# Convolution gates, latent norm and the experts' sum regrouped in a two-block network kernel

### What is the reference?

```python
def expert_block(args):                       # first block, a token's two experts are added with their gates
    xb, e = args
    a = jax.nn.silu(xb @ w1[e]) * (xb @ w3[e])
    return a @ w2[e]
...
y = jnp.zeros((n + 1, d), h.dtype).at[row_tok].add(yb * row_gate[:, None].astype(h.dtype))
...
for layer in range(DEPTH_2):                  # second block
    hx = rmsnorm(x, g_pre[layer]) * (1.0 + scale_x) + shift_x
    hc = rmsnorm(ctx, g_pre[layer]) * (1.0 + scale_c) + shift_c
...
cq_x, ckv_x, kr_x, gate_x = jnp.split(hx @ w_in, split_at, axis=-1)        # latent attention
q = (rmsnorm(cq, g_q) @ w_q).reshape(bb, m, A_HEADS, A_NOPE + A_ROPE)
kv = (rmsnorm(ckv, g_kv) @ w_kv).reshape(bb, m, A_HEADS, A_NOPE + A_VDIM)
...
z = v                                                                      # convolution
for o in range(C_ORDER):
    z = gx[o] * bidir_long_conv(z, filt[:, 0, o], filt[:, 1, o], filt_bias[o])
return (z * jax.nn.silu(gate)) @ w_out
```

### Which lines change?

The convolution keeps four buffers of each factor; GpSimd multiplies `g1` by `gate` ahead, and VectorE multiplies the bank once by that product. In latent attention the squares of the latents are taken while the rope columns are formed, and the normed latents are turned between the units of the gate columns, with two banks of the projection; the norm stage is gone, and tokens are projected with the context first. The stage of the flag, the sum of the experts and the norm ahead of layer 0 become one: SyncE waits for the scatters, the two weight groups of layer 0 are loaded behind the rows, context tiles are normed first, and the last two tiles of x are left to the projection that follows.

```diff
-def load_ahead(sp, w, r):
+def load_ahead(sp, w, r, in_use=None):
 
     Stage.loaded_ahead = min(2, r.groups)
     for g in range(Stage.loaded_ahead):
+        if in_use is not None:
+            sp.wait_ge(*in_use[g])
         load_group(sp, w, g, r, g)
...
+        if latent is not None:
+            latent.begin(st, main[-2:], [(s_out[u], n) for u, n in enumerate(plan[2][2])], consts)
+
...
+                if latent is not None and ended is not None:
+                    ended(ranges.index(r))
+
+        def beside_latent(r, g):
+
+            return latent is not None and r is ranges[-1] and isinstance(g, int)
 
...
-                        if opens(r, g) and u == turn_at:
-                            normed.turn_on_tensor(pe, 0)
+                        if opens(r, g) and 0 <= u - turn_at < len(last_tiles):
+                            normed.turn_on_tensor(pe, u - turn_at)
+                        if beside_latent(r, g):
+                            latent.turn_on_tensor(pe, g * len(r.units) + u)
...
+                def ended(i):
+                    if i == 1:
+                        latent.squares_on_scalar(act, nc.scalar)
+                    elif i == 2:
+                        latent.norm_on_scalar(act, nc.scalar)
+                each(act, body, ended)
...
+class LatentNorm:
+
+
+    def __init__(self, parts, scratch):
+        self.parts = parts
+        self.squares = [scratch[:, e * A_QR:(e + 1) * A_QR] for e in range(2)]
+        self.tiles = [(q, t) for q, part in enumerate(parts) for t in range(part.tiles)]
+        self.blocks = [(q, c, first, n) for q, part in enumerate(parts)
+                       for first, n in ((0, XT), (XT, part.tiles - XT)) if n for c in range(part.width // P)]
+
+    def begin(self, st, banks, written, consts):
+
+        n = len(self.tiles)
+        self.banks, self.written, self.consts = banks, written, consts
+        self.sums, self.root, self.inv = (st.sb(f"latent_{k}", [P, n]) for k in ("sums", "root", "inv"))
+        self.s_sq = st.sems("latent_squared", 2)
+        self.s_mean = st.sem("latent_mean_ready")
+        self.s_root = st.sem("latent_root_ready")
+        self.s_inv = st.sem("latent_inverse_ready")
+        self.s_normed = st.sems("latent_normed", 2)
+        self.s_turned = st.sem("latent_turned")
+        self.s_copied = st.sems("latent_copied", 2)
+
+    def rows_of(self, k):
+
+        q, t = self.tiles[k]
+        return self.parts[q].x[:, t, 0:self.parts[q].width]
+
+    def rows_written(self, eng):
+
+        for s, count in self.written:
+            eng.wait_ge(s, count)
+
+    def squares_on_scalar(self, act, scalar):
+
+        self.rows_written(act)
+        for k in range(0, len(self.tiles), 2):
+            if k:
+                act.wait_ge(self.s_sq[0], k // 2)
+            scalar.activation(self.squares[0][:, 0:self.parts[self.tiles[k][0]].width], self.rows_of(k), ACT.Square,
+                              accum_out=self.sums[:, k:k + 1]).then_inc(self.s_sq[0], 1)
+
+    def squares_on_vector(self, dve, vector):
+
+        self.rows_written(dve)
+        for k in range(1, len(self.tiles), 2):
+            if k > 1:
+                dve.wait_ge(self.s_sq[1], k // 2)
+            x = self.rows_of(k)
+            vector.tensor_tensor_reduce(out=self.squares[1][:, 0:self.parts[self.tiles[k][0]].width], in0=x, in1=x,
+                                        scale=1.0, scalar=0.0, op0=ALU.mult, op1=ALU.add,
+                                        accum_out=self.sums[:, k:k + 1]).then_inc(self.s_sq[1], 1)
+        n = len(self.tiles)
+        dve.wait_ge(self.s_sq[0], (n + 1) // 2)
+        dve.wait_ge(self.s_sq[1], n // 2)
+        at = 0
+        for part in self.parts:
+            cols = self.sums[:, at:at + part.tiles]
+            vector.tensor_scalar(cols, cols, 1.0 / part.width, None, ALU.mult).then_inc(self.s_mean, 1)
+            at += part.tiles
+
+    def norm_on_scalar(self, act, scalar):
+
+        act.wait_ge(self.s_mean, len(self.parts))
+        scalar.activation(self.root[:], self.sums[:], ACT.Sqrt, bias=self.consts["eps"][:]).then_inc(self.s_root, 1)
+        act.wait_ge(self.s_inv, 1)
+        for k in range(0, len(self.tiles), 2):
+            x = self.rows_of(k)
+            scalar.activation(x, x, ACT.Copy, scale=self.inv[:, k:k + 1]).then_inc(self.s_normed[0], 1)
+
+    def norm_on_vector(self, dve, vector):
+
+        dve.wait_ge(self.s_root, 1)
+        vector.reciprocal(self.inv[:], self.root[:]).then_inc(self.s_inv, 1)
+        dve.wait_ge(self.s_inv, 1)
+        for k in range(1, len(self.tiles), 2):
+            x = self.rows_of(k)
+            vector.tensor_scalar(x, x, self.inv[:, k:k + 1], None, ALU.mult).then_inc(self.s_normed[1], 1)
+
+    def turn_on_tensor(self, pe, i):
+
+        for m in range(2 * i, min(2 * i + 2, len(self.blocks))):
+            q, c, first, n = self.blocks[m]
+            if m == 0:
+                for e in range(2):
+                    pe.wait_ge(self.s_normed[e], (len(self.tiles) + 1 - e) // 2)
+            pe.wait_ge(self.s_copied[m % 2], m // 2)
+            for t in range(n):
+                mm = pe.transpose(self.banks[m % 2][:, t * P:(t + 1) * P],
+                                  self.parts[q].x[:, first + t, c * P:(c + 1) * P], self.consts["identity"][:])
+            mm.then_inc(self.s_turned, 1)
+
+    def copy(self, eng, i, e, copy):
+
+        m = 2 * i + e
+        if m < len(self.blocks):
+            q, c, first, n = self.blocks[m]
+            part = self.parts[q]
+            at = part.at + first * P
+            eng.wait_ge(self.s_turned, m + 1)
+            copy(part.out_T[:, c, at:at + n * P], self.banks[e][:, 0:n * P], part.scale(c)).then_inc(self.s_copied[e], 1)
+
+    def copy_on_scalar(self, act, scalar, i):
+
+        self.copy(act, i, 0, lambda dst, src, gain: scalar.activation(dst, src, ACT.Copy, scale=gain))
+
+    def copy_on_vector(self, dve, vector, i):
+
+        self.copy(dve, i, 1, lambda dst, src, gain: vector.tensor_scalar(dst, src, gain, None, ALU.mult))
+
+
+LEFT_TILES = 2
...
                 for tile, src in tiles:
-                    sp.dma_start(tile, src).then_inc(s_tiles, 16)
-                load_ahead(sp, consts["weights"], following)
-                sp.wait_ge(s_tiles, 16 * len(tiles))
+                    sp.dma_start(tile, src).then_inc(Stage.tiles_in, 16)
...
-                for s in range(2):
-                    pool.wait_ge(s_x[s], 16 * E // 2 + x0[s])
-                    pool.wait_ge(s_stored[s], 16 * E // 2 + stored0[s])
...
-
-def rest_stage(nc, experts, routed, slot_info, results, consts):
+    return [(s_x[s], 16 * E // 2 + x0[s]) for s in range(2)] + [(s_stored[s], 16 * E // 2 + stored0[s]) for s in range(2)]
+
+
+def rest_and_combine(nc, experts, routed, slot_info, results, consts, x_rows, passes, post_gates, following, ahead, n_tiles):
+
+
+    def passes_stored(eng):
+
+        for s, count in passes:
+            eng.wait_ge(s, count)
...
+        rows_of = [experts.arena[:, k * D:(k + 1) * D] for k in range(2 * XT)]
+        gated = PostGates(st, post_gates)
+        normed = TileNorm(st, following[:-LEFT_TILES], [st.psum(f"turned{b}", [P, BANK]) for b in range(2)], consts)
+        s_rows = st.sems("rows_in", 2 * XT)
+        s_added = st.sem("expert_added")
+        of_token = results.rearrange("(j t p h) n -> j t p (h n)", j=2, t=XT, h=2)
...
                 where_used(nc.sync, program)
+                passes_stored(sp)
+                for k in range(XT):
+                    for j in range(2):
+                        sp.dma_start(rows_of[2 * k + j], of_token[j, k]).then_inc(s_rows[2 * k + j], 16)
+                load_ahead(sp, consts["weights"], ahead)
+                gated.store(sp)
+                sp.wait_ge(Stage.tiles_in, 16 * n_tiles)
 
...
+                gated.on_tensor(pe)
+                for k in range(len(normed.tiles)):
+                    normed.turn_on_tensor(pe, k)
...
+                act.wait_ge(Stage.tiles_in, 16 * n_tiles)
+                for k in range(len(normed.tiles)):
+                    if k >= CT:
+                        act.wait_ge(s_added, 2 * (k - CT) + 2)
+                    normed.root_on_scalar(act, nc.scalar, k)
+                    normed.norm_on_scalar(act, nc.scalar, k)
+                    if k >= CT - 1:
+                        for m in range(CT) if k == CT - 1 else [k - 1] if k > CT else []:
+                            normed.copy_on_scalar(act, nc.scalar, m)
+                normed.copy_on_scalar(act, nc.scalar, len(normed.tiles) - 1)
...
+                dve.wait_ge(Stage.tiles_in, 16 * n_tiles)
+                gated.on_vector(dve, nc.vector)
+                for k in range(CT):
+                    normed.norm_on_vector(dve, nc.vector, k)
+                for k in range(CT):
+                    normed.copy_on_vector(dve, nc.vector, k)
+                for k in range(XT):
+                    for j in range(2):
+
```

(144 more changed lines are left out.)

44 lines of the change are left out of this document (23 added, 21 removed).

### What did one profiled run look like?

The page is one execution under the profiler, slowest core; times in us unless marked ns, Lnnn a source line. Parts: engine busy times, 40 slices in busy tenths (PEclk is TensorE's granted clock), DMA queues, the critical chain, the costliest instruction groups (busy, mean ns, idle before and its releaser), DMA issues. The chain is left out here.

```text
span 3282.5 us, 34715 instructions
## 1 busy us (share of the span) xinstructions
PE 3004.3 (92%) x13879; PEld 1796.3 (55%) x13879; DVE 1045.8 (32%) x2190; ACT 744.4 (23%) x1670; POOL 155.7 (5%) x256
## 2 busy tenths in 40 slices
PE   6999997999999589899999999999997685998999
PEld 3447755555454275567645666555554243464674
DVE  3441442322222120125331047333310873201242
ACT  2111551000000021234330148420001110312442
POOL 0000000011011000000000002001110001000000
PEclk9999997999999889999999999999998897999999
DMA  6665445999999811120101220012223224022200
GB/s 224 231 231 192 155 161 158 382 385 391 388 389 387 318 37 52 39 77 1 39 0 52 65 78 2 14 64 89 89 90 131 82 71 147 0 58 55 74 1 32
DMA packets 242839, 445.59 MB, mean 136 GB/s; under 512 B 26799, under 2 KB 108927, under 8 KB 239356
## 3 DMA queue, kind: packets, MB, share of 16 engines
q1 hardware_dynamic: 230678, 407.15, 35.3%
q0 software_dynamic: 9488, 22.11, 1.9%
q10 hardware_dynamic: 2518, 14.16, 1.0%
HBM read 413.20 MB, written 37.78 MB: 137 GB/s over the span
## 5 line engine op out<-in xcount | busy, mean ns | idle before, releaser
L361 PE MATMUL hyena_in_main<-hT,weight_slots 128*128 128x256 f32 (+1 forms) x1024 | 332.9, 488 | 5.0 <-PEq L1240 5.0
L361 PEld LDWEIGHTS hyena_in_main<-hT,weight_slots 128*128 128x128 f32 x1024 | 195.4, 191 | 141.7 <-issue 128.6
L2496 PE MATMUL moe_ph<-expert_weights,moe_x_T 128*64 128x256 f32 x2048 | 241.2, 389 | 15.4 <-DMA expert_weights<-w 7.4
L2496 PEld LDWEIGHTS moe_ph<-expert_weights,moe_x_T 128*64 128x64 f32 x2048 | 147.1, 140 | 124.6 <-issue 44.1
L361 PE MATMUL swa_in_main<-hT,weight_slots 128*128 128x512 f32 (+1 forms) x576 | 190.6, 491 | 5.0 <-PEq L1240 5.0
L1263 PE MATMUL post_y<-expert_weights,hT 128*128 128x512 f32 x384 | 168.1, 597 | 21.2 <-PEq L3339 20.0
L1460 PE MATMUL qkv_main<-hT,weight_slots 128*128 128x512 f32 (+1 forms) x384 | 167.8, 580 | 0.9 <-PEq L1017 0.9
L361 PE MATMUL mla_down_main<-hT,weight_slots 128*128 128x512 f32 (+1 forms) x448 | 159.3, 516 | 0.9 <-DVE expert_weights L461 0.9
L361 PEld LDWEIGHTS swa_in_main<-hT,weight_slots 128*128 128x128 f32 x576 | 110.3, 192 | 84.8 <-issue 77.7
L361 PE MATMUL mla_up_main<-expert_weights,weight_slots 128*128 128x512 f32 (+1 forms) x416 | 146.5, 511 | 2.8 <-PEq L1017 2.4
L1263 PE MATMUL post_y<-expert_weights 128*128 128x512 f32 x320 | 138.5, 593 | 1.6 <-PEq L799 1.6
(11 more groups left out here) (407 smaller groups left out, 4069.0 us busy)
## 6 DMA issues: line engine op xcount, KB each, us to landing
expert_weights<-w SPq DMA_DIRECT2D x96, 2048.0 KB, 21.4
first_w_out<-w_mod SPq DMA_DIRECT2D x12, 2048.0 KB, 8.3
expert_weights<-w_mod SPq DMA_DIRECT2D x12, 2048.0 KB
weight_slots<-w_in SPq DMA_DIRECT2D x16, 1024.0 KB
weight_slots<-c_w_in SPq DMA_DIRECT2D x16, 1024.0 KB
weight_slots<-a_w_in SPq DMA_DIRECT2D x14, 1024.0 KB
expert_weights<-scr_spectra SPq DMA_DIRECT2D x12, 1024.0 KB, 4.8
weight_slots<-b_w_in SPq DMA_DIRECT2D x10, 1024.0 KB
```

What stands on the lines that cost most here:

```text
L361: mm = pe.matmul(main[u][0:unit.rows, 0:unit.cols], lhsT, rhs, start=(c == 0), stop=(c == r.kc - 1))
L2496: mm = pe.matmul(bank[half * T:(half + 1) * T, 0:HF], x_T[:, c, :], w[:, c, half * HF:(half + 1) * HF], start=(c == 0), stop=(c == KD - 1))
```

### How long did it take before?

| what | us |
| --- | --- |
| median of three runs | 3281.36 (3276.39 to 3281.51) |
| the profiled execution, its own time | 3284.2 |
| its span in the profile | 3282.5 |
| TensorE busy | 3004.3 (92%) |
| VectorE busy | 1045.8 (32%) |
| ScalarE busy | 744.4 (23%) |
| GpSimd busy | 155.7 (5%) |
| last scatter of the expert stage, issued at | 1122.80 |

### What was predicted before the run?

The prediction took TensorE's matmuls (92% busy) as the bound and priced three idle spells: 12 + 9 + 18 = 39 us less, giving 3242 us, range 3224 to 3262.

### What happened to the run time?

The edit saved 1.3% of the run time.

The kernel takes 3239.28 us after the change (3235.97 to 3240.54, four runs), against 3281.0 before: a ratio of 0.9873, interval 0.9861 to 0.9885, or 41.7 us. The profiled execution after took 3235.97 us, with a span of 3234.3.

What follows compares the result with a forecast made beforehand.

Steps and rivals of the forecast that it cites:

- 12 us for the experts' sum: Experts to layer 0: about 24 us from row-load issue to first matmul replaces 32.3, with loads 6 us earlier; gain 12 us.
- 9 for the latent norm: Latent attention, both layers: TensorE's idle wait before the transposes goes, less 4 us of new stalls; twice 4.5, 9 us.
- 18 for the convolution: Convolution: output weights issued earlier let the projection start 13 us sooner, and about 5 us come in the half before.
- new stalls: Latent norm: squares delaying the rope columns and normed tiles not ready after the first gate unit, put at 4 us.
- the stage end when rows, weights and gate store had drained from the queue: Experts to layer 0: weights queue behind the rows, about 6 us, gate store behind them; about 24 us to first matmul.
- where 6 had been estimated: Experts to layer 0: with only SyncE waiting for the scatters, the row loads come 6 us earlier.
- where 2 had been put down: Projection of layer 0: the transposes left to it give back 2 us of the gain.
- the output weights would be issued 10 us earlier: End of the convolution: with factors made ahead, the issue of the output weights moves about 10 us earlier.
- a load of some 13 us: End of the convolution: the 4 MB output-weight load, some 13 us, sets the projection's start near 2755, gaining 13 us.
- about 5 more in the half before: Convolution, the half before the last: the change gains about 5 us there, besides the 13 us at the projection.
- the one from factors made ahead to early loads: Convolution: GpSimd's second product held up the next factors' loads, so factors made ahead bring the output-weight issue about 10 us earlier.
- VectorE's wait for the spectrum: End of the convolution: the spectrum comes 7.58 us late, named in the account of TensorE's 20.00 us of idleness.

### Why the total was right and its terms were not

**The main cause.** TensorE stood idle in three places, waiting for small work of other engines and for loads, and the change shortened each of these spells. Put back one at a time, the latent norm as a stage of its own cost 17.1 us, the flag, the experts' sum and the norm as three stages 9.3, and the convolution's old buffers and products 8.0: 34.4 of the 41.7 us. Of the 7 us that remain, about 2.3 are seen in the traces: the loads of the next stage's weights slot by slot, which none of the three kernels puts back, shortened the wait ahead of the latents' transposes from 9.18 and 8.43 us to 8.02 and 7.26. The rest is within the spread of these medians, whose runs lie 3 to 10 us apart, and isn't attributed.

**The total, 3242 us forecast and 3239.28 measured, is met by errors that cancel, and that is luck.** The forecast added 12 us for the experts' sum, 9 for the latent norm and 18 for the convolution. The traces before and after give 10.9, 21.0 and 12.3.

**Latent norm: mis-sized by half.** The forecast had TensorE's wait ahead of the transposes, 9.18 us, go, let the transposes cost their 5.90 us beside the gate columns, and put 4 us in each layer on new stalls, from squares delaying the rope columns and from tiles not ready after the first unit of the gate columns. (9.18 less 4 is 5.2; the forecast put 4.5 a layer.) No such stall came. The squares end at 1227.3, before the first rope unit's result is there at 1229.8, and the latents are normed by 1238.1 while that first unit lasts from 1234.52 to 1241.6. The 36 transposes cost 0.88 us for each eight, 0.43 for four, about 4 us in all. Before, 16.3 us lay between the last gate column (1328.59) and the second projection (1344.89); after, 4 us of transposes and 1.65 of stage change remain, and 16.3 - 5.6 is the 10.7 measured. The forecast also took the gap from one row, which leaves out the 1.22 us of stage change behind it.

**Experts' sum: the size nearly held, for another reason.** The forecast had the stage end when rows, weights and gate store had drained from the queue, about 24 us from the issue of the row loads to the first matmul. It took 25.5 us (1131.67 to 1157.16). But with the weights loaded in the expert stage again the kernel took 3238.56 us, the same, so the queue is not what ends it. VectorE comes to the additions only at 1142.5, behind the context tiles, and tile norms stand between them until 1155.4, with hardly a pause; all rows have landed by 1146.3 and no longer pace them. That this chain is what ends the stage is read from the trace and was not tested by shortening it. The rows themselves were issued 7.4 us earlier after the last scatter (9.3 us in place of 16.7), where 6 had been estimated. The tiles left to the projection and its slow start gave back 3.3 us, where 2 had been put down: the shift of 14.6 us at its first matmul is 11.3 at the rope columns.

**Convolution: overpriced, and the gain put down to the wrong half of the change.** The forecast had GpSimd's second product hold up the loads of the next factors; with factors made ahead the output weights would be issued 10 us earlier, and a load of some 13 us would set the start: 13 us, and about 5 more in the half before. Counted from the first result of the second half, the weights are issued 24.8 us behind it in place of 34.9, 10 us earlier as forecast. The load does set the start, but it took 15.9 us from issue to first matmul, hardly less than the 16.2 of before, so this half gave 10.3. Why it took 15.9 isn't shown: with the same loads ahead of it, it took 13.5, 14.2 and 15.9 us in the kernels that change only another part. Of the 5 us in the half before, 2.0 came (50.2 us to 48.1 from its first result to the results of the second half). The step that failed outright is the one from factors made ahead to early loads. With two buffers in place of four, the factors still made ahead, the kernel took 3246.0 us, 1.3 us from the 3247.3 with the whole convolution put back: nearly all of the gain needs the four buffers, which the forecast did not name. VectorE's wait for the spectrum, which the forecast named, stayed (7.72 us, 7.58 before). With the weights issued by ScalarE instead, 4.3 us earlier, the kernel took 3236.56 us, no difference clear of the spread, and the factors then ended last. What pays, then, is that the last factors are requested ahead of the 4 MB of weights and not behind them. The Trainium skill, "DMA: Bandwidth & Descriptors", section "Queues, rings and completion order", says that on each DMA engine the descriptors of one issuing queue are consumed in ring order, and that an engine takes turns between queues packet by packet. The traces agree: behind the weights on SyncE's queue, with two buffers, GpSimd has the last factors some 14 us after the weights are issued (2720.93 to 2734.94), and with the weights on ScalarE's queue the last factors, requested by 2716.8, come in beside them by about 2727.7.

### What carries over to other kernels?

Where the bounding engine idles at a stage's edge, small work of other engines can be moved beside its long instructions: 3.1 us of norms on ScalarE and VectorE under 7.1 us of TensorE's matmuls cost nothing here. In a queue, count what stands ahead of the last small load: two more buffers for each factor, which let it be requested ahead of a 4 MB load, were worth 6.7 us, and the new order of the products 1.3 us with two buffers, which is within the spread. When a change has two halves, run each alone before one of them is given the gain. Price each idle spell from the end of the work before to the start of the work behind it, and check after the result whether the terms held, not only their sum.

### What did the runs show of the hardware?

After two of its idle spells TensorE starts slowly. In the view of stretches of the changed kernel (length, busy time of PE, PEld, DVE, ACT and POOL, then granted clock, DMA share, GB/s):

```profile
1131.60:1157.10 25.50, 8.24 (x33) 6.41 (x33) 18.01 (x35) 15.63 (x34) 0.00 (x0) 0.50 0.72 250
1157.10:1159.10 2.00, 1.94 (x5) 1.61 (x6) 0.57 (x2) 1.74 (x4) 0.00 (x0) 0.50 0.05 12
1159.10:1161.10 2.00, 2.00 (x8) 1.65 (x7) 0.34 (x3) 1.74 (x5) 0.00 (x0) 0.69 0.00 0
1161.10:1163.10 2.00, 2.00 (x11) 1.76 (x10) 0.40 (x1) 1.02 (x2) 0.00 (x0) 1.00 0.00 0
...
2729.20:2732.20 3.00, 2.96 (x4) 1.41 (x5) 0.00 (x0) 0.00 (x0) 0.00 (x0) 0.50 1.10 363
2732.20:2734.20 2.00, 2.00 (x3) 0.73 (x3) 0.00 (x0) 0.00 (x0) 0.00 (x0) 0.58 1.09 345
2734.20:2750.00 15.80, 15.80 (x38) 7.03 (x37) 2.65 (x4) 2.95 (x6) 0.00 (x0) 1.00 0.03 11
```

The granted clock is 0.50 (1.2 GHz) in the merged stage, where TensorE turns a few tiles, and still so at the projection's first matmuls; from 1161.10 it is 1.00 (2.4 GHz). It is 0.50 again behind the 14.76 us wait for the output weights, at 2729.20, and 1.00 from 2734.20. The projection's first 32 matmuls take 8.5 us up to the transposes behind them (1157.16 to 1165.70), where the next 16 take 3.45 (1166.58 to 1170.03), or 6.9 for 32, so this shortened but not removed idle spell keeps about 1.6 us of its price. Before, where 46 transposes ran up to the projection, TensorE came to the rope columns 62.2 us behind its first matmul; after, 65.5 us, with 16 transposes and the slow start between. The Trainium skill, "TensorE: Matmul & The Clock Gate", Part 1, says that a clock gate lets through half or all of the pulses by how busy the array has lately been; the trace shows these two levels, and 0.69 and 0.58 in the stretches in which it rises.
